# Sample tile's high and low halves side by side in two passes, and the sample tile ahead of the last prompt tile

## The chip, the cores and the metric

One core of a Trainium2 chip runs the whole program. The metric is device microseconds of one execution, as the median of several runs. A 0.2% difference is 3.65 us here.

## The reference

One layer of a decoder is computed in float32 for a prompt of 1024 tokens and for 64 sample tokens (8 sequences of 8 new tokens). Two token mixers run side by side (a convolution module and latent attention); their normalised outputs are joined to a row of 1024 values per token. What the change touches comes after that:

```
x = x + mix @ w_out                                   # 1024 -> 1024
h = rms_norm(x, norm_ffn)
x = x + (silu(h @ w_gate) * (h @ w_up)) @ w_down      # 2816 wide
x = x + sigmoid(rms_norm(x, norm_ple) @ w_ple_gate) * (pe @ w_ple_proj)
```

`pe` is an embedding of 256 values for each token. The outputs are the new `x` of the prompt and of the sample, and the new caches.

## The kernel before

**Tiles.** Tokens are cut into eight prompt tiles of 128 rows (0 to 7) and one sample tile of 64 rows (8, `TILES`; `NS` = 64, `NT` = 9). `x2` holds the residual rows of all nine.

**Split products.** A float32 product is made of three matmuls of fp32r parts: each operand is split into a high part and a low rest, and the three are high by high, high by low, low by high. `split_mm` (L1964 to L1968) issues the three into one PSUM accumulation. In the two stages that the change touches the tokens are the stationary operand (128 x 128 for a prompt tile, 128 x 64 for the sample) and 512 columns of a weight stream past it. A product of one tile with a 1024 x 1024 weight is 8 slices of the inner dimension x 2 halves of the columns x 3 = 48 matmuls.

**Out projection** (`wout`, L2361 and on). Tiles go in the order of `OUT_TILES`: 7, 6, 0 to 5, then the sample. For each, ACT copies the transposed mix into `m_hi` and DVE subtracts it into `m_lo` (`low_m`, L1713). After the matmuls DVE adds the result to `x2` (`residual`, L1757), and the norm follows: a square with its sum on ACT (`nt_act`), the mean on DVE, a power of -1/2 on POOL, the scaling on DVE, eight transposes on TensorE (`h_T`), the gain on DVE (`gain_h`), the high part on ACT and the low part on POOL (`low_h`, L882).

**The first FFN group.** TensorE's list goes straight on from the last tile of the out projection: transposes of the tile before, then the first of three blocks of tokens once the first weights are split. These are copied by ACT (L1299), which waits until the sample's out projection is halfway (`c_wout_half`), and subtracted by DVE (L1865). Block 1 waits for the sample's residual and transposes, and for `low_h` of the tile before the sample; block 2 waits for that of the sample. Eleven groups follow in a loop.

**The last stage** (PLE), for t from 0 to 8. TensorE's list for a tile: the gate product with `w_pg` into PSUM banks 3 and 4 (48 matmuls), the eight transposes of the next tile, the projection of `pe` with `w_pp` into banks 5 and 6 (12 matmuls), two transposes of the next `pe`; then the next tile. DVE's list for a tile: mean and scaling of the next tile, `part_h4` twice (gain, high part, low part; each time half of the inner dimension), then the two closing operations over 1024 columns (L1952: times `pe` product, L1953: plus `x2`), then the low part of `pe`. ACT squares the next tile, makes the sigmoid of banks 3 and 4 (L1368) and copies the high part of `pe`. TensorE's gate product of a tile waits for the sigmoid of the one before and for `part_h4`. SP stores each finished tile.

The orders on each engine are written out by hand and joined by semaphores; each engine runs its own list in order.

Of the kernel before, what the change touches and what calls it, by code (L numbers as in the profile page):

```python
# [18 lines left out]
P = 128  # L19
# [3 lines left out]
NS = NSEQ * TQ  # L23
# [48 lines left out]
OUT_TILES = [7, 6, 0, 1, 2, 3, 4, 5, TILES]  # L72
GATE_AFTER = [1 + max(OUT_TILES.index(t) for t in range(-(-NTOK // P)) if t * P < at + n) for at, n in BLOCKS]
# [38 lines left out]
def build(nc, A, O):  # L112
    ctx = ExitStack()
    with ctx:
# [449 lines left out]
        def _(sp):  # L564
# [140 lines left out]
            for s in range(2):  # L705
                sp.dma_start(p_in[s], pp_v[s]).then_inc(s_(f"p_loaded{s}"), 16)
            sp.dma_start(w_pg[1], pg_v[1]).then_inc(s_("w_pg_loaded1"), 16)
            sp.dma_start(w_pp, A["w_ple_proj"][0].rearrange("(k p) n -> p k n", p=P)).then_inc(s_("w_pg_loaded1"), 16)
            for t in range(NT):
                s = t % 2  # L710
                if t + 2 < NT:
                    sp.wait_ge(s_("ppT_done"), t + 1)
                    sp.dma_start(*((p_in[s], pp_v[t + 2]) if t + 2 < TILES else (p_in[s][0:NS, :], ps_v))).then_inc(s_(f"p_loaded{s}"), 16)
                sp.wait_ge(s_("y_ready"), t + 1)
                if t < TILES:
                    sp.dma_start(yp_v[t], y_out[s]).then_inc(s_(f"y_stored{s}"), 16)
            sp.dma_start(O[1].rearrange("b q n -> (b q) n"), y_out[0][0:NS, :]).then_inc(s_("y_stored0"), 16)

            sp.wait_ge(s_("y_stored0"), 16 * (TILES // 2 + 1))
# [6 lines left out]
        def _(pool):  # L726
# [180 lines left out]
            for t in range(NT):  # L907
                nt_pool(pool, "c", NT + t + 1, rows_of(t), 0)
# [3 lines left out]
        def _(act):  # L912
# [430 lines left out]
            def x_square(t):  # L1343
                if t >= 1:
                    act.wait_ge(s_("c_xT"), NT + t)
                if t == TILES:
                    act.wait_ge(s_("w_low_dve"), 7 + KC + 5)
                nt_act(act, "c", NT + t + 1, x2[0:rows_of(t), t, :], rows_of(t), 0, xn4)

            def high_p(t):  # L1350
                r = rows_of(t)
                act.wait_ge(s_("ppT_done"), t + 1)
                nc.scalar.activation(p_hi_r[:, :, 0:r], ps[:, 2, 0:2 * P].rearrange("p (k c) -> p k c", c=P)[:, :, 0:r], ACT.Copy).then_inc(s_("m_high"), 1)
# [7 lines left out]
            for t in range(NT):  # L1361
                if t + 1 < NT:
                    x_square(t + 1)
                act.wait_ge(s_("pg_done"), t + 1)
                if t >= 1:
                    act.wait_ge(s_("y_ready"), t)
                r = rows_of(t)
                nc.scalar.activation(sg[0:r, :], ps[0:r, 3:5, :].rearrange("p a n -> p (a n)"), ACT.Sigmoid).then_inc(s_("sg_ready"), 1)  # L1368
                if t + 1 < NT:
                    high_p(t + 1)  # L1370
# [3 lines left out]
        def _(dve):  # L1374
# [538 lines left out]
            def part_h4(t, b):  # L1913

                n, k = rows_of(t), slice(4 * b, 4 * b + 4)
                dve.wait_ge(s_("c_xT"), NT + t + 1)
# [4 lines left out]
                nc.vector.tensor_tensor(h4_lo_r[:, k, 0:n], h4_full[:, k, 0:n], h4_hi[:, k, 0:n], ALU.subtract).then_inc(s_("h4_split"), 1)  # L1921

            def low_p(t):
                r = rows_of(t)
                dve.wait_ge(s_("m_high"), 2 * NT + t + 1)
# [14 lines left out]
            for t in range(NT):  # L1940
                r = rows_of(t)
                if t + 1 < NT:
                    m = rows_of(t + 1)
                    nt_dve_mean(dve, "c", NT + t + 2, m, 0)
                    nt_dve_scale(dve, "c", NT + t + 2, x2[0:m, t + 1, :], m, 0, xn4)
                    part_h4(t + 1, 0)
                    part_h4(t + 1, 1)
                dve.wait_ge(s_("sg_ready"), t + 1)
                dve.wait_ge(s_("pp_done"), t + 1)
                if t >= 2:  # L1950
                    dve.wait_ge(s_(f"y_stored{t % 2}"), 16 * (t // 2))
                ch.link(nc.vector.tensor_tensor(sg[0:r, :], sg[0:r, :], ps[0:r, 5:7, :].rearrange("p a n -> p (a n)"), ALU.mult))  # L1952
                nc.vector.tensor_tensor(y_out[t % 2][0:r, :], sg[0:r, :], x2[0:r, t, :], ALU.add).then_inc(s_("y_ready"), 1)  # L1953
                if t + 1 < NT:
                    low_p(t + 1)
# [3 lines left out]
        def _(pe):  # L1959
# [357 lines left out]
            def wout(i, ks):  # L2317
# [3 lines left out]
                for k in ks:  # L2321
# [143 lines left out]
            def p_T(t):  # L2465
                r = rows_of(t)
                pe.wait_ge(s_(f"p_loaded{t % 2}"), 16 * (t // 2 + 1))
                for k in range(PLE // P):
                    last = tr(ps[:, 2, k * P:k * P + r], p_in[t % 2][0:r, k * P:(k + 1) * P], ident[0:r, 0:r])
                last.then_inc(s_("ppT_done"), 1)  # L2470
# [6 lines left out]
            for t in range(NT):  # L2477
                r = rows_of(t)
                if t >= 1:
                    pe.wait_ge(s_("sg_ready"), t)  # L2480
                for k in range(KC):
                    if k % 4 == 0:
                        pe.wait_ge(s_("h4_split"), 2 * t + k // 4 + 1)
                    if t == 0 and k % 2 == 0:
# [3 lines left out]
                    for h in range(2):  # L2488
                        w = slice(h * HALF, (h + 1) * HALF)
                        last = split_mm(ps[0:r, 3 + h, :], left, (right[0][:, w], right[1][:, w]), start=(k == 0), stop=(k == KC - 1))  # L2490
                last.then_inc(s_("pg_done"), 1)
                if t + 1 < NT:
                    nt_pe(pe, "c", NT + t + 2, rows_of(t + 1), xn4, 0)
                pe.wait_ge(s_("ppT_ready"), t + 1)
                if t == 0:
                    pe.wait_ge(s_("w_low_dve"), 7 + KC + 6)
                    pe.wait_ge(s_("dn_evac"), DOWNS * GROUPS)
                else:
                    pe.wait_ge(s_("y_ready"), t)
                for k in range(PLE // P):  # L2500
                    left, right = (p_hi_r[:, k, 0:r], p_lo_r[:, k, 0:r]), (w_pp_hi_r[:, k, :], w_pp_lo_r[:, k, :])
                    for h in range(2):
                        w = slice(h * HALF, (h + 1) * HALF)
                        last = split_mm(ps[0:r, 5 + h, :], left, (right[0][:, w], right[1][:, w]), start=(k == 0), stop=(k == PLE // P - 1))
                last.then_inc(s_("pp_done"), 1)
                if t + 1 < NT:
                    p_T(t + 1)
# [36 lines left out]
```

## Time and profile before

| | |
|---|---|
| Median of 3 runs | 1824.62 us (1824.05 to 1825.17) |
| Profiled execution, its own time | 1825.16 us |
| Its span, first to last instruction | 1823.3 us |
| Mean granted clock of TensorE | 0.990 of full speed |
| TensorE (PE) busy | 1754.5 us, 96% of the span |
| DVE / ACT / POOL busy | 1029.8 / 526.8 / 389.0 us |

PE is the matmul side of TensorE and PEld its weight loads, which overlap it. A matmul's shown duration contains its pipeline, so the distance between starts is what one more of them costs. L with a number is a line of the kernel; a helper's line stands for all of its callers.

### The profile page before, as it was taken

The page shows a single profiled execution, that of the slowest core. Times are in us where ns is not written, and L with a number is a line of the kernel's source. Part 1 is how long each engine was busy: PE and PEld are TensorE (multiplying, and loading weights), DVE is VectorE, ACT ScalarE, POOL GpSimd, SP SyncE. Part 2 cuts the span into 40 slices and gives each one's busy share as a digit, 9 for nine tenths or more (in the row PEclk, how much of TensorE's full clock was granted, in tenths as well). Part 3 has the DMA queues.
Part 4 walks back from the last instruction along what each step waited for, and adds up shares of the span by engine and source line. Part 5 has one row for each costly group of instructions (what it writes and reads, how often), then busy time and mean ns, then how long its engine had stood idle before and what let it go on. Part 6 is the DMA issues. An engine that isn't in the chain of part 4 may idle for free.

```text
span 1823.3 us, 27190 instructions
## 1 busy us (share of the span) xinstructions
PE 1754.5 (96%) x10268; PEld 1555.5 (85%) x10268; DVE 1029.8 (56%) x1675; ACT 526.8 (29%) x1042; POOL 389.0 (21%) x262
## 2 busy tenths in 40 slices
PE   7999899999999999899999999999999999999998
PEld 6999786666888888778899899898898998998886
DVE  5475886775898898856434424324334334244543
ACT  5202355654544444644311111111111111112111
POOL 2204594221555556513200000000000000000000
PEclk9999998999999999999999999999999999999999
DMA  6301000001422222120111111111111111112011
GB/s 200 118 5 42 14 1 0 1 25 32 139 64 54 70 68 70 50 81 1 47 47 47 46 46 46 46 46 46 31 40 45 46 46 46 46 70 78 30 47 39
DMA packets 108947, 91.89 MB, mean 50 GB/s; under 512 B 25571, under 2 KB 97792, under 8 KB 108845
## 3 DMA queue, kind: packets, MB, share of 16 engines
q1 hardware_dynamic: 106851, 89.63, 16.3%
q8 instruction: 57, 0.93, 0.2%
q10 hardware_dynamic: 2002, 1.03, 0.2%
q14 instruction: 37, 0.30, 0.1%
HBM read 84.73 MB, written 6.26 MB: 50 GB/s over the span
## 4 chain that ended last, share of the span: by engine, by line
PE 80%; DVE 7%; POOL 4%; ACT 3%; issue 3%; SPq 2%; DMA 1%; ACTq 0%; POOLq 0%; DVEq 0%
PE ps L1966 22%; PE ps L1968 22%; PE ps L1967 22%; POOL stats L753 2%; PE ps L2378 2%; PE ps L2208 1%; PE ps L538 1%; SPq L626 1%; PE ps L1973 1%; DVE arena L1791 1%; PE ps L2165 1%; DVE arena L1419 1%; PE ps L2270 1%; PE ps L2161 1%; PE ps L2167 1%
## 5 line engine op out<-in xcount | busy, mean ns | idle before, releaser
L1966 PE MATMUL ps<-h_hi,w_hi 128*128 128x384 f32 (+1 forms) x1056 | 346.1, 328 | 0.0
L1967 PE MATMUL ps<-h_lo,w_hi 128*128 128x384 f32 (+1 forms) x1056 | 345.9, 328 | 0.0
L1968 PE MATMUL ps<-h_hi,w_lo 128*128 128x384 f32 (+1 forms) x1056 | 345.9, 328 | 0.0
L1888 DVE TENSOR_TENSOR gate_s<-gate_s,ps 128x384 f32<-128x384 f32 (+1 forms) x66 | 35.1, 532 | 339.1 <-PE ps L1968 339.1
L887 POOL TENSOR_TENSOR arena<-arena,mhalf 128x32 f32<-128x32 f32 x32 | 176.4, 5513 | 128.9 <-DVE arena L1795 128.9
L532 POOL TENSOR_TENSOR stats<-stats,mhalf 128x1 f32<-128x1 f32 (+1 forms) x18 | 9.9, 553 | 888.7 <-DVE stats L522 888.7
L1967 PEld LDWEIGHTS ps<-h_lo,w_hi 128*128 128x128 f32 x1056 | 198.9, 188 | 0.5
L1966 PEld LDWEIGHTS ps<-h_hi,w_hi 128*128 128x128 f32 x1056 | 198.9, 188 | 0.5
L1968 PEld LDWEIGHTS ps<-h_hi,w_lo 128*128 128x128 f32 x1056 | 198.9, 188 | 0.0
L1900 DVE TENSOR_TENSOR arena<-arena,ps 128x512 f32<-128x512 f32 x187 | 128.5, 687 | 122.6 <-PE ps L1968 108.4
L1966 PE MATMUL ps<-cw_hi,pT_hi 128*128 128x288 f32 x512 | 162.0, 316 | 9.9 <-DVE pT_lo L1706 5.6
L1419 DVE SCALAR_TENSOR_TENSOR arena<-arena,tapw 128x1024 f32<-128x1024 f32 x120 | 161.8, 1348 | 1.5
L1967 PE MATMUL ps<-cw_lo,pT_hi 128*128 128x288 f32 x512 | 151.0, 295 | 0.0
L1968 PE MATMUL ps<-cw_hi,pT_lo 128*128 128x288 f32 x512 | 150.9, 295 | 0.0
L1966 PE MATMUL ps<-wd_hi,act 128*128 128x512 f32 x352 | 138.7, 394 | 0.3 <-DVE arena L1900 0.3
L1967 PE MATMUL ps<-wd_lo,act 128*128 128x512 f32 x352 | 137.5, 391 | 0.0
L1968 PE MATMUL ps<-wd_hi,act 128*128 128x512 f32 x352 | 137.4, 390 | 0.0
L1327 ACT ACTIVATE gate_s<-ps 128x384 f32<-128x384 f32 (+1 forms) x66 | 31.1, 473 | 365.2 <-PE ps L1968 365.2
L1178 ACT ACTIVATE arena<-ps 128x512 f32<-128x512 f32 x128 | 76.6, 598 | 123.8 <-PE ps L1968 123.7
L1966 PEld LDWEIGHTS ps<-cw_hi,pT_hi 128*128 128x128 f32 x512 | 96.3, 188 | 15.8 <-DVE pT_lo L1706 9.3
L1791 DVE TENSOR_REDUCE arena<-arena 128x8 f32<-128x512 f32 x128 | 86.5, 681 | 23.8 <-ACT arena L1179 23.1
L1967 PEld LDWEIGHTS ps<-cw_lo,pT_hi 128*128 128x128 f32 x512 | 96.4, 188 | 0.6
(328 smaller groups left out, 3574.5 us busy)
## 6 DMA issues: line engine op xcount, KB each, us to landing
arena<-in_cache_ckv SPq DMA_DIRECT2D x128, 128.0 KB, 2.1
w_raw<-in_w_gate SPq DMA_DIRECT2D x22, 512.0 KB, 4.0
w_raw<-in_w_up SPq DMA_DIRECT2D x22, 512.0 KB, 5.2
arena<-in_x_prompt SPq DMA_DIRECT2D x16, 512.0 KB, 5.3
w_uk<-in_w_down SPq DMA_DIRECT2D x11, 512.0 KB, 3.5
w_uv<-in_w_down SPq DMA_DIRECT2D x11, 512.0 KB, 4.2
gw_raw<-in_w_in SPq DMA_DIRECT2D x8, 512.0 KB, 6.3
w_out<-in_w_out SPq DMA_DIRECT2D x1, 4096.0 KB, 13.5
```

The lines of the kernel that those rows point to most:

```text
L753: return nc.gpsimd.tensor_tensor(out, ms, mhalf[0:ms.shape[0], 0:count], ALU.pow)
L887: nc.gpsimd.tensor_tensor(rstd_k[:, 4 * q:4 * q + 4, :], ms_k[:, 4 * q:4 * q + 4, :], mhalf[:, 0:4 * NH].rearrange("p (g h) -> p g h", h=N ...
L1178: nc.scalar.activation(ksq[n % 2].rearrange("p (a n) -> p a n", a=2), ps[:, bank:bank + 2, kc], ACT.Square)
L1327: nc.scalar.activation(gate_s[:, at:at + n], ps[:, 2 * b, 0:n], ACT.Silu).then_inc(s_("silu_ready"), 1)
L1419: ins = nc.vector.scalar_tensor_tensor(y_of(c), glu[:, c, k:k + SEQ], tapw[:, c, k:k + 1], y_of(c), ALU.mult, ALU.add)
L1791: nc.vector.reduce_sum(ms_k[:, g, :], ksq[g % 2].rearrange("p (h d) -> p h d", d=DN), AXX)\
L1888: ch.link(nc.vector.tensor_tensor(gate_s[:, c], gate_s[:, c], ps[:, 2 * b + 1, 0:n], ALU.mult))
L1900: nc.vector.tensor_tensor(d, d, ps[:, 6 + e % 2, :], ALU.add).then_inc(s_("dn_evac"), 1)
L1966: mm(out, left[0], right[0], start=start, stop=False)
L1967: mm(out, left[0], right[1], start=False, stop=False)
L1968: return mm(out, left[1], right[0], start=False, stop=stop)
L2378: last = mm(ps[h, O_BANK, 0:KL + 1], p_tok[:, g, :], pages[s][:, g, :], start=(g < 2), stop=(g >= NPAGE - 1))
```

## The change

The sample tile's 64 high columns and 64 low columns now lie side by side in one 128-wide stationary operand. Two matmuls replace three: both halves by the weight's high part, both halves by its low part. The rows 0 to 63 of the result come from the high half, the rows 64 to 127 from the low half, and the two are added afterwards (the product low by low, left out before, is now included). This is done in the out projection and in the PLE gate product. In the out projection DVE adds the two halves to `x2` in two operations; in the PLE stage DVE copies rows 64 to 127 to `sg`, adds rows 0 to 63, and ACT's sigmoid runs on `sg` in place. In the PLE stage the sample comes eighth and prompt tile 7 last. TensorE's gate product of tile 7 waits for the two sums (`s_done`), and the sums stand in DVE's list ahead of `part_h4` of tile 7. The last tile's two closing operations and its store are made in halves of 512 columns, the first of which starts when half of the `pe` product is done; for all tiles the `pe` product is now made column half by column half.

```diff
+PLE_TILES = list(range(TILES - 1)) + [TILES, TILES - 1]
...
+                else:
+                    for h in range(2):
+                        w = slice(h * HALF, (h + 1) * HALF)
+                        sp.wait_ge(s_("y_ready"), j + h + 1)
+                        sp.dma_start(yp_v[t][:, w], y_out[s][:, w]).then_inc(s_(f"y_stored{s}"), 16)
...
+                if t == TILES:
+
+                    act.wait_ge(s_("s_done"), 2)
+                    nc.scalar.activation(sg[0:NS, :], sg[0:NS, :], ACT.Sigmoid).then_inc(s_("sg_ready"), 1)
+                else:
+                    act.wait_ge(s_("pg_done"), j + 1)
+                    nc.scalar.activation(sg, ps[:, 3:5, :].rearrange("p a n -> p (a n)"), ACT.Sigmoid).then_inc(s_("sg_ready"), 1)
...
-                nc.vector.tensor_tensor(m_lo_r[:, k, 0:r], ps[:, M_BANK(i) + half, :].rearrange("p (k c) -> p k c", c=P)[:, :, 0:r], m_hi[:, k, 0:r],
+                low = m_hi_r[:, k, NS:P] if r == NS else m_lo_r[:, k, 0:r]
+                nc.vector.tensor_tensor(low, ps[:, M_BANK(i) + half, :].rearrange("p (k c) -> p k c", c=P)[:, :, 0:r], m_hi[:, k, 0:r],
...
-                nc.vector.tensor_tensor(x2[r, t, :], ps[r, OUT[i % 2]:OUT[i % 2] + 2, :].rearrange("p a n -> p (a n)"), x2[r, t, :],
-                                        ALU.add).then_inc(s_("x2_ready"), 1)
+                parts = [slice(0, NS), slice(NS, P)] if t == TILES else [r]
+                for part in parts:
+                    last = nc.vector.tensor_tensor(x2[r, t, :], ps[part, OUT[i % 2]:OUT[i % 2] + 2, :].rearrange("p a n -> p (a n)"), x2[r, t, :], ALU.add)
+                    if part != parts[-1]:
+                        ch.link(last)
+                last.then_inc(s_("x2_ready"), 1)
...
+            def gated(j, h, count):
+
+                t, s = PLE_TILES[j], j % 2
+                r, w = slice(0, rows_of(t)), slice(h[0] * HALF, h[-1] * HALF + HALF)
+                dve.wait_ge(s_("pp_done"), count)
+                ch.link(nc.vector.tensor_tensor(sg[r, w], sg[r, w], ps[r, 5 + h[0]:6 + h[-1], :].rearrange("p a n -> p (a n)"), ALU.mult))
+                nc.vector.tensor_tensor(y_out[s][r, w], sg[r, w], x2[r, t, w], ALU.add).then_inc(s_("y_ready"), 1)
...
+                if t == TILES:
+
+                    dve.wait_ge(s_("pg_done"), j + 1)
+                    dve.wait_ge(s_("y_ready"), j)
+                    ch.link(nc.vector.tensor_copy(sg[0:NS, :], ps[NS:P, 3:5, :].rearrange("p a n -> p (a n)")))
+                    nc.vector.tensor_tensor(sg[0:NS, :], sg[0:NS, :], ps[0:NS, 3:5, :].rearrange("p a n -> p (a n)"), ALU.add).then_inc(s_("s_done"), 1)
+                if j + 1 < NT:
+                    part_h4(j + 1, 0)
+                    part_h4(j + 1, 1)
+                dve.wait_ge(s_("sg_ready"), j + 1)
...
+                if j + 1 < NT:
+                    gated(j, (0, 1), j + 1)
+                    low_p(j + 1)
+                else:
+                    gated(j, (0,), j + 1)
+                    gated(j, (1,), j + 2)
...
+            def pair_mm(out, left, right, start, stop):
+
+                mm(out, left, right[0], start=start, stop=False)
+                return mm(out, left, right[1], start=False, stop=stop)
...
+                        if r == NS:
+                            last = pair_mm(ps[:, OUT[i % 2] + h, :], m_hi_r[:, k, :], (wo_hi_r[k][:, h * HALF:(h + 1) * HALF], wo_lo_r[:, k, h * HALF:(h + 1) * HALF]),
+                                           start=(k == 0), stop=(k == KC - 1))
+                            continue
...
+                if j >= 1 and PLE_TILES[j - 1] == TILES:
+                    pe.wait_ge(s_("s_done"), 2)
+                elif j >= 1:
+                    pe.wait_ge(s_("sg_ready"), j)
...
+                        if t == TILES:
+                            last = pair_mm(ps[:, 3 + h, :], h4_hi_r[:, k, :], (right[0][:, w], right[1][:, w]), start=(k == 0), stop=(k == KC - 1))
...
+                    if h == 1 or j == NT - 1:
+                        last.then_inc(s_("pp_done"), 1)
```

## Rows read from the trace of the kernel before

**Rows 1.** The page, chain that ended last, shares of the span by engine.

```profile
PE 80%; DVE 7%; POOL 4%; ACT 3%; issue 3%; SPq 2%; DMA 1%; ACTq 0%; POOLq 0%; DVEq 0%
```

**Rows 2.** Windows: stretch and length, busy us (count) of PE, PEld, DVE, ACT, POOL, clock, DMA.

```profile
884.20:895.40 11.20, 11.20 (x52) 6.60 (x51) 5.29 (x7) 4.01 (x4) 2.91 (x2) 1.00 0.01 1
...
1788.10:1799.20 11.10, 11.10 (x50) 9.01 (x49) 4.50 (x7) 1.42 (x3) 0.53 (x1) 1.00 0.12 49
...
1803.40:1814.50 11.10, 11.10 (x50) 6.51 (x49) 2.54 (x3) 0.28 (x1) 0.00 (x0) 1.00 0.12 47
```

**Rows 3.** Timeline of PE, sample's out projection: start, duration in us, engine, line, operation.

```profile
884.22 0.47 PE L1966 MATMUL ps<-wo_hi,m_hi 128*64 128x512 f32 x1
...
895.15 0.39 PE L1968 MATMUL ps<-wo_hi,m_lo 128*64 128x512 f32 x1
...
896.17 0.42 PE L1966 MATMUL ps<-h_hi,w_hi 128*128 128x384 f32 x1
```

**Rows 4.** Timelines of ACT, DVE, POOL and PE around the first FFN group.

```profile
890.10 1.92 ACT L1299 ACTIVATE w_hi<-w_raw 128x2048 fp32r<-128x2048 f32 x1 [4.06 <-PE ps L1968]
...
892.05 2.29 DVE L1865 TENSOR_TENSOR w_lo<-w_raw,w_hi 128x2048 fp32r<-128x2048 f32 x1 [3.97 <-ACT w_hi L1299]
895.58 1.22 DVE L1766 TENSOR_TENSOR arena<-ps,arena 64x1024 f32<-64x1024 f32 x1 [1.24 <-PE ps L1968]
...
893.04 3.55 POOL L882 TENSOR_TENSOR h_lo<-h_full,h_hi 128x1024 fp32r<-128x1024 f32 x1 [6.19 <-ACT h_hi L1231]
...
900.53 2.40 POOL L882 TENSOR_TENSOR h_lo<-h_full,h_hi 128x1024 fp32r<-128x1024 f32 x1 [1.74 <-ACT h_hi L1231]
...
905.33 0.44 PE L1966 MATMUL ps<-h_hi,w_hi 128*128 128x384 f32 x1
```

**Rows 5.** Timelines of PE, PEld and DVE in the last stage, tiles 6, 7, sample.

```profile
1784.40 1.04 PE L538 MATMUL ps<-ident,arena 128*128 128x128 f32 x8
...
1785.48 0.69 DVE L1919 TENSOR_TENSOR h_full<-ps,gcol 128x512 f32<-128x512 f32 x1 [7.14 <-PE ps L538]
...
1786.66 0.69 DVE L1921 TENSOR_TENSOR h_lo<-h_full,h_hi 128x512 fp32r<-128x512 f32 x1
...
1788.19 0.48 PE L1966 MATMUL ps<-w_pg_hi,h_hi 128*128 128x512 f32 x1
...
1792.57 0.74 DVE L527 TENSOR_SCALAR arena<-arena,stats 64x1024 f32<-64x1024 f32 x1 [0.65 <-POOL stats L532]
...
1800.28 0.19 PEld L1967 LDWEIGHTS ps<-w_pp_lo,p_hi 128*128 128x128 f32 x1
...
1803.39 0.44 PE L1966 MATMUL ps<-w_pg_hi,h_hi 128*64 128x512 f32 x1
...
1803.67 0.13 PEld L1968 LDWEIGHTS ps<-w_pg_hi,h_lo 128*64 128x64 f32 x1
...
1814.27 0.39 PE L1968 MATMUL ps<-w_pg_hi,h_lo 128*64 128x512 f32 x1
```

**Rows 6.** Groups by line and shape, DVE copies: count, busy us, mean ns, idle before.

```profile
L1621 DVE COPY arena<-ps 128x512 f32<-128x512 f32 x32 | 21.9, 684 | 0.9 <-PE ps L2181 0.8
...
L1936 DVE COPY arena<-arena 64x512 f32<-64x512 f32 x1 | 0.4, 423 | 0.0
```

**Rows 7.** Timeline of the end: sigmoid, last matmul, closing operation, store.

```profile
1814.70 1.02 ACT L1368 ACTIVATE arena<-ps 64x1024 f32<-64x1024 f32 x1 [10.93 <-PE ps L1968]
...
1817.03 0.40 PE L1968 MATMUL ps<-w_pp_hi,p_lo 128*64 128x512 f32 x1
1817.52 1.21 DVE L1952 TENSOR_TENSOR arena<-arena,ps 64x1024 f32<-64x1024 f32 x1 [11.55 <-issue]
...
1820.01 0.51 SPq L717 DMA_DIRECT2D out<-arena  x1
```

**Rows 8.** Windows, columns as in Rows 2: two stretches in which PE idles.

```profile
768.00:770.00 2.00, 0.42 (x2) 0.02 (x1) 1.97 (x3) 2.00 (x4) 2.00 (x1) 1.00 0.37 33
...
216.00:220.00 4.00, 1.00 (x9) 0.87 (x8) 3.93 (x10) 0.00 (x0) 1.97 (x3) 0.76 0.00 0
```

More of the change, by code:

```diff
@@ L705, in _ @@
             for s in range(2):
-                sp.dma_start(p_in[s], pp_v[s]).then_inc(s_(f"p_loaded{s}"), 16)
+                sp.dma_start(p_in[s], pp_v[PLE_TILES[s]]).then_inc(s_(f"p_loaded{s}"), 16)
             sp.dma_start(w_pg[1], pg_v[1]).then_inc(s_("w_pg_loaded1"), 16)
             sp.dma_start(w_pp, A["w_ple_proj"][0].rearrange("(k p) n -> p k n", p=P)).then_inc(s_("w_pg_loaded1"), 16)
[L709 to L715, printed above, removed]
-                    sp.dma_start(yp_v[t], y_out[s]).then_inc(s_(f"y_stored{s}"), 16)
-            sp.dma_start(O[1].rearrange("b q n -> (b q) n"), y_out[0][0:NS, :]).then_inc(s_("y_stored0"), 16)
-            sp.wait_ge(s_("y_stored0"), 16 * (TILES // 2 + 1))
+            for j, t in enumerate(PLE_TILES):
+                s = j % 2
+                if j + 2 < NT:
+                    after = PLE_TILES[j + 2]
+                    sp.wait_ge(s_("ppT_done"), j + 1)
+                    sp.dma_start(*((p_in[s], pp_v[after]) if after < TILES else (p_in[s][0:NS, :], ps_v))).then_inc(s_(f"p_loaded{s}"), 16)
+                if t == TILES:
+                    sp.wait_ge(s_("y_ready"), j + 1)
+                    sp.dma_start(O[1].rearrange("b q n -> (b q) n"), y_out[s][0:NS, :]).then_inc(s_(f"y_stored{s}"), 16)
+                elif j < NT - 1:
+                    sp.wait_ge(s_("y_ready"), j + 1)
+                    sp.dma_start(yp_v[t], y_out[s]).then_inc(s_(f"y_stored{s}"), 16)
+                else:
[3 more added lines that the diff above has]
+                        sp.dma_start(yp_v[t][:, w], y_out[s][:, w]).then_inc(s_(f"y_stored{s}"), 16)
+            sp.wait_ge(s_("y_stored0"), 16 * (TILES // 2 + 2))
             sp.wait_ge(s_("y_stored1"), 16 * (TILES // 2))
@@ L906, in _ @@
             low_h(NT - 1)
-            for t in range(NT):
-                nt_pool(pool, "c", NT + t + 1, rows_of(t), 0)
+            for j, t in enumerate(PLE_TILES):
+                nt_pool(pool, "c", NT + j + 1, rows_of(t), 0)
         @block.scalar
@@ L1360, in _ @@
             act.wait_ge(s_("dn_evac"), DOWNS * GROUPS)
[L1361 to L1370, printed above, removed]
+            for j, t in enumerate(PLE_TILES):
+                if j + 1 < NT:
+                    x_square(j + 1)
+                if j >= 1:
+                    act.wait_ge(s_("y_ready"), j)
+                if t == TILES:
[5 more added lines that the diff above has]
+                if j + 1 < NT:
+                    high_p(j + 1)
         @block.vector
@@ L1920, in part_h4, with low_p @@
                 ch.link(nc.vector.tensor_copy(h4_hi_r[:, k, 0:n], h4_full[:, k, 0:n]))
[L1921 to L1925, printed above, removed]
+                low = h4_hi_r[:, k, NS:P] if t == TILES else h4_lo_r[:, k, 0:n]
+                nc.vector.tensor_tensor(low, h4_full[:, k, 0:n], h4_hi[:, k, 0:n], ALU.subtract).then_inc(s_("h4_split"), 1)
+            def low_p(j):
+                r = rows_of(PLE_TILES[j])
+                dve.wait_ge(s_("m_high"), 2 * NT + j + 1)
                 nc.vector.tensor_tensor(p_lo_r[:, :, 0:r], ps[:, 2, 0:2 * P].rearrange("p (k c) -> p k c", c=P)[:, :, 0:r], p_hi[:, :, 0:r],
                                         ALU.subtract).then_inc(s_("ppT_ready"), 1)
+            def gated(j, h, count):
[4 more added lines that the diff above has]
+                nc.vector.tensor_tensor(y_out[s][r, w], sg[r, w], x2[r, t, w], ALU.add).then_inc(s_("y_ready"), 1)
             with ch.loop(GROUPS - 1, 12) as g:
@@ L1939, in _ @@
             nc.vector.tensor_tensor(w_pp_lo_r, w_pp, w_pp_hi, ALU.subtract).then_inc(s_("w_low_dve"), 1)
[L1940 to L1955, printed above, removed]
+            for j, t in enumerate(PLE_TILES):
+                if j + 1 < NT:
+                    after = PLE_TILES[j + 1]
+                    m = rows_of(after)
+                    nt_dve_mean(dve, "c", NT + j + 2, m, 0)
+                    nt_dve_scale(dve, "c", NT + j + 2, x2[0:m, after, :], m, 0, xn4)
+                if t == TILES:
[3 more added lines that the diff above has]
+                    nc.vector.tensor_tensor(sg[0:NS, :], sg[0:NS, :], ps[0:NS, 3:5, :].rearrange("p a n -> p (a n)"), ALU.add).then_inc(s_("s_done"), 1)
+                if j + 1 < NT:
+                    part_h4(j + 1, 0)
+                    part_h4(j + 1, 1)
+                dve.wait_ge(s_("sg_ready"), j + 1)
+                if j >= 2:
+                    dve.wait_ge(s_(f"y_stored{j % 2}"), 16 * (j // 2))
+                if j + 1 < NT:
+                    gated(j, (0, 1), j + 1)
[3 more added lines that the diff above has]
+                    gated(j, (1,), j + 2)
         @block.tensor
@@ L2474, in _ @@
             group(GROUPS - 1, False, True)
-            for t in range(NT):
+            for j, t in enumerate(PLE_TILES):
                 r = rows_of(t)
-                if t >= 1:
-                    pe.wait_ge(s_("sg_ready"), t)
+                if j >= 1 and PLE_TILES[j - 1] == TILES:
+                    pe.wait_ge(s_("s_done"), 2)
+                elif j >= 1:
+                    pe.wait_ge(s_("sg_ready"), j)
                 for k in range(KC):
                     if k % 4 == 0:
-                        pe.wait_ge(s_("h4_split"), 2 * t + k // 4 + 1)
-                    if t == 0 and k % 2 == 0:
+                        pe.wait_ge(s_("h4_split"), 2 * j + k // 4 + 1)
+                    if j == 0 and k % 2 == 0:
                         pe.wait_ge(s_("w_low_dve"), 7 + KC + k // 2 + 1)
@@ L2489, in _ @@
                         w = slice(h * HALF, (h + 1) * HALF)
-                        last = split_mm(ps[0:r, 3 + h, :], left, (right[0][:, w], right[1][:, w]), start=(k == 0), stop=(k == KC - 1))
+                        if t == TILES:
+                            last = pair_mm(ps[:, 3 + h, :], h4_hi_r[:, k, :], (right[0][:, w], right[1][:, w]), start=(k == 0), stop=(k == KC - 1))
+                        else:
+                            last = split_mm(ps[0:r, 3 + h, :], left, (right[0][:, w], right[1][:, w]), start=(k == 0), stop=(k == KC - 1))
                 last.then_inc(s_("pg_done"), 1)
[L2492 to L2495, printed above, removed]
+                if j + 1 < NT:
+                    nt_pe(pe, "c", NT + j + 2, rows_of(PLE_TILES[j + 1]), xn4, 0)
+                pe.wait_ge(s_("ppT_ready"), j + 1)
+                if j == 0:
                     pe.wait_ge(s_("w_low_dve"), 7 + KC + 6)
@@ L2498, in _ @@
                 else:
[L2499 to L2507, printed above, removed]
+                    pe.wait_ge(s_("y_ready"), j)
+                left = [(p_hi_r[:, k, 0:r], p_lo_r[:, k, 0:r]) for k in range(PLE // P)]
+                for h in range(2):
+                    w = slice(h * HALF, (h + 1) * HALF)
+                    for k in range(PLE // P):
+                        last = split_mm(ps[0:r, 5 + h, :], left[k], (w_pp_hi_r[:, k, w], w_pp_lo_r[:, k, w]), start=(k == 0), stop=(k == PLE // P - 1))
+                    if h == 1 or j == NT - 1:
+                        last.then_inc(s_("pp_done"), 1)
+                if j + 1 < NT:
+                    p_T(j + 1)
 _INS = ["x_prompt", "x_sample", "cache_ckv", "cache_kpe", "state_conv", "page_table", "p_prompt", "p_sample",
```

28 lines of the change are left out of this document (15 added, 13 removed).

## The prediction

> **What bounds the kernel now.** I read the chain that ended last first: four fifths of it are TensorE [rows 1]. Then the windows of the stages that the change touches: in each PE is busy from end to end at a granted clock of 1.00 [rows 2], which is the 2.4 GHz level. So time is won here by taking matmuls away, as long as nobody else becomes late, and the work is to find who is next. For that I read the timelines of all engines at the three joints: the first FFN group [rows 3, 4], the passage from one tile to the next in the last stage [rows 5], and the end [rows 7].
>
> **What it removes.** In the out projection the sample's 48 matmuls start at 884.22 and the last of them at 895.15 [rows 3]: 10.93 / 47 = 0.2326 us each. 16 fall away: 3.72 us. In the PLE gate product they run from 1803.39 to 1814.27 [rows 5]: 10.88 / 47 = 0.2315 us, so 16 are 3.70 us. Together 7.42 us.
>
> The 64 matmuls that stay get a stationary operand of 128 columns instead of 64. Its load takes 0.19 instead of 0.13 us [rows 5]. The spacing does not show it: a prompt tile and the sample tile both put 50 matmuls into 11.10 us [rows 2]. I take nothing; the upper bound is 64 x 0.06 = 3.8 us, if no load were covered. The Trainium skill speaks against the change here ("TensorE: Matmul & The Clock Gate", section "LDWEIGHTS (loading the stationary operand)"): a load's time goes with its columns, at P / 1.2 ns. An estimate by that page is 53 ns more for each load and 3.4 us in 64, if they showed. The trace agrees that the load grows, and the window rows show it covered.
>
> **What waits at the first FFN group.** TensorE would now reach it at 896.17 - 3.72 = 892.45. The first weights must be split by then. Their copy on ACT starts 0.30 after the halfway point of the sample's product (884.22 + 24 x 0.2326 = 889.80; row 890.10 [rows 4]). Half is now 16 matmuls, so it starts at 884.22 + 3.72 + 0.30 = 888.24, ends 1.92 later at 890.16, and DVE's subtraction takes 2.29 more, to 892.48. With about 0.05 for the signal TensorE starts at 892.55: a wait of 0.10 us. Before, it had 896.17 - 894.34 = 1.8 us to spare, because only 16 x 0.2326 / 2 of the saving goes in ahead of the halfway point.
>
> DVE then adds the sample's two halves to x2: a second operation of 1.22 us and a gap of 0.03 [rows 4]. Queued behind it on DVE are the mean, the gain of the tile before and the scaling; ACT's square and POOL's power and low part wait for those; TensorE's block 1 waits for them all. DVE's first residual can start when its subtraction ends, at about 892.40 instead of 895.58, so this chain moves by -3.18 + 1.25 = -1.93: the low part of the tile before (900.53 + 2.40 = 902.93) ends at 901.00. TensorE would want it at 905.33 - 3.62 = 901.71 [rows 4]. So 0.7 us hides the second residual, and I take nothing. If that cover goes, for example because POOL's low part takes 3.55 as it does beside the DVE subtraction instead of 2.40 [rows 4], the wait is 0.4 us. The sample's own transposes and block 2 come later by the length of a block and have more room. After that the groups are a loop bound by TensorE, and the saving is carried through.
>
> **What waits in the last stage.** Let T be the start of tile 7's transposes, just after the sample's 32 gate matmuls. What TensorE does until the next gate product takes 1788.19 - 1784.40 = 3.79 us [rows 5]; it has the same 8 + 12 + 2 instructions here. On DVE, before: gain, high and low part of the first half run from 1785.48 to 1787.35, 1.87 us, and are ready 0.84 us ahead of need. Now the two sums come first. The sigmoid in the same place starts 0.43 after the start of the last gate matmul [rows 5, 7], which is T + 0.20. The copy of 64 x 1024 from PSUM is shown nowhere. A copy of 128 x 512 from PSUM takes 0.684 [rows 6] and an operation over 1024 columns from PSUM 1.21 [rows 7], so I take 1.22; lower bound 2 x 0.423 = 0.85, the SBUF copy that moves rows 64 to 127 to rows 0 to 63 [rows 6], upper bound 2 x 0.684 = 1.37. With a gap of 0.03 and the add of 1.21 the sums are done at T + 2.66, and the first half of tile 7 at T + 4.5. TensorE gets it at T + 4.55: a stall of 0.76 us (bounds 0.39 and 0.91). The named wait, for the sums themselves, is over at T + 2.7 and costs nothing; it is the halves queued behind the sums that are late. The second half, 1.8 us later, has 24 matmuls or 5.6 us of room.
>
> Tile 7's scaled rows are needed at T. Before, they were ready at 1793.31, 5.1 after the gate product's start [rows 5]; that product is now 7.4 long, so 2.3 us remain. The sample's closing operations run behind `part_h4` on DVE, by about T + 9; TensorE needs them only after tile 7's gate product, at T + 15. ACT's sigmoid on SBUF is off the path. SP and POOL get the same instructions in another order, all with a tile's time (15 us) to spare.
>
> **The end.** Before, 1820.01 - 1817.03 = 2.98 us lie between the start of the last matmul and the store [rows 7]. Now the first half's multiply starts 6 matmuls earlier: L - 1.39 + 0.49 = L - 0.90 (the 0.49 is row 1817.52 less row 1817.03). The sigmoid is over by then (start of the last gate matmul 12 x 0.2315 = 2.78 before L, plus 0.43, plus 1.02: L - 1.33). Operations over 512 columns take 0.69 [rows 5], so the first half ends at L + 0.51; the second half's two follow at once, to L + 1.92, and the store goes out at L + 1.95. Saved: 1.03 us. The tile has 128 rows instead of 64, but half the columns: the second store is 256 KB as before, so I take its landing as equal. If it queued wholly behind the first, which goes out 1.4 us earlier, the end would be about 0.5 us later than before; if landing were shorter, 0.4 us more is won. So -1.4 to +0.5.
>
> **The sum.** -3.72 + 0.10 - 3.70 + 0.76 - 1.03 = -7.59 us. Against the profiled execution's own 1825.16 (its span 1823.3 and 1.9 around it) that is 1817.57. The median of the runs lies 0.54 below that execution, so I predict 1817.0 (-0.42%). A measurement here can tell about 0.2%, 3.65 us, from no change.
>
> **The rivals.**
> - *The first FFN group gives the out projection's share back.* The first split weights or POOL's low part come late by what was saved. For: the margins shrink to nothing and to 0.7 us. Against: the chain would have to be 4.3 us longer than worked out. Up to 3.6 lost: 1820.6.
> - *The wider weight loads show.* +3.8: 1820.8. Against: the two windows with 50 matmuls each.
> - *No difference that can be told* (1821.0 to 1828.3): both stages give back most of the saving, for instance the rival above together with sums that take twice as long (stall 3.2, the end as before): about 1824.
> - *Slower: the clock falls at the stall.* PE idle for most of two microseconds at 768 kept 1.00; at 216 to 220, with 1.00 busy of 4.00 us, the mean was 0.76 [rows 8], so part of it was at the lower level of 1.2 GHz. If the stall ahead of tile 7 grew past the first of these towards 3 us, the 60 matmuls behind it could run at twice 0.2325: 13.9 us more, 1831. From about 48 slow ones on it ends slower than now by 0.2%. Against: the stall is forecast at 0.76, less than half of an idle time that left the clock alone. The Trainium skill states this as a rule ("TensorE: Matmul & The Clock Gate", Part 1): an idle TensorE is throttled to the lower level. The two window rows agree with it, and by that rule a stall of this size changes nothing.
>
> **How the numbers follow.** The forecast 0.74; the FFN group gives back 0.10; loads show 0.05; no difference 0.07; clock 0.04. The forecast's own range is 1815.8 (best bounds and 0.5 for the spread of runs) to 1818.8 (worst bounds of stall, cover and store). To hold 8 in 10 I reach to 1820.2, into the first rival. Faster by over 0.2% (below 1821.0): 0.74 + 0.10 and half of the load's 0.05, 0.87. Same 0.09, slower 0.04.
>
> **What would show it.** 32 matmuls at the old spacing in each of the sample's two stages; the first FFN matmul some 3.6 us earlier; one PE wait of 0.4 to 0.9 us ahead of tile 7's gate product, released by DVE's low part (L1921 before); store of the last half some 2 us after the last matmul's start. Wrong would be: a spacing above 0.24 us, PE waiting on POOL's low part in block 1, a stall above 1.5 us, or a clock below 1.00 in the last 20 us.

## The result, and the profile after

| | before | after |
|---|---|---|
| Median of 5 runs each | 1824.62 us (1821.9 to 1834.5) | 1816.8 us (1813.3 to 1821.7) |
| Ratio, 95% interval | | 0.9948 [0.9928, 0.9969] |
| Profiled execution / its span | 1825.16 / 1823.3 us | 1813.33 / 1811.5 us |

The kernel became faster, by more than the 0.2% that a measurement can tell. The median after lies 0.2 us from the predicted 1817.0. The ratio puts the time lower: 0.9948 x 1824.62 = 1815.1, which is 0.7 us below the predicted range's low end of 1815.8.

The span fell by 11.8 us. To see where, I cut it at four starts that both traces have: the sample's out projection (t0), the first FFN matmul (F), the last matmul (L), the end of the span.

| | before | after | difference | predicted |
|---|---|---|---|---|
| start of the span to t0 | 884.22 | 880.99 | -3.23 | 0 |
| t0 to F | 11.95 | 8.37 | -3.58 | -3.62 |
| F to L | 920.86 | 917.85 | -3.01 | -2.94 |
| L to the end | 6.27 | 4.29 | -1.98 | -1.03 |

The first row lies ahead of all changed code; the experiments come back to it. Behind t0 8.57 us were won, where 7.59 were forecast, and nearly all of the difference is in the last row. (The end of a span is printed to 0.1 us, so the last row holds to about 0.05.)

**The out projection.** TensorE's timeline after, from the sample's first matmuls to the second block of the FFN (start, duration in us, engine, line, operation; its answer to [rows 3]):

```profile
880.99 0.48 PE L2009 MATMUL ps<-wo_hi,m_hi 128*128 128x512 f32 x1
881.31 0.39 PE L2010 MATMUL ps<-wo_lo,m_hi 128*128 128x512 f32 x1
...
888.27 0.40 PE L2010 MATMUL ps<-wo_lo,m_hi 128*128 128x512 f32 x1
...
889.36 0.45 PE L2003 MATMUL ps<-h_hi,w_hi 128*128 128x384 f32 x1
...
898.54 0.44 PE L2003 MATMUL ps<-h_hi,w_hi 128*128 128x384 f32 x1
```

The weight operand is 128*128 now, and from 881.31 to 888.27 there are 30 steps of 0.2320 us, where the 46 steps behind the first were 0.2309 before (884.53 to 895.15): the wider loads cost about a thousandth of a microsecond a step, 0.03 in all. Block 1 starts 898.54 - 889.36 = 9.18 behind block 0; before it was 905.33 - 896.17 = 9.16 [rows 3, 4]. So the second residual is covered. The other engines there (the bracket is the idle time before an instruction and what ended it; the answer to [rows 4]):

```profile
885.06 1.92 ACT L1308 ACTIVATE w_hi<-w_raw 128x2048 fp32r<-128x2048 f32 x1 [2.26 <-PE ps L2010]
887.01 2.29 DVE L1884 TENSOR_TENSOR w_lo<-w_raw,w_hi 128x2048 fp32r<-128x2048 f32 x1 [2.17 <-ACT w_hi L1308]
889.22 2.47 DVE L1783 TENSOR_TENSOR arena<-ps,arena 64x1024 f32<-64x1024 f32 x2
895.55 2.41 POOL L891 TENSOR_TENSOR h_lo<-h_full,h_hi 128x1024 fp32r<-128x1024 f32 x1 [1.87 <-ACT h_hi L1240]
```

DVE's split weights end at 887.01 + 2.29 = 889.30, TensorE goes on at 889.36. POOL's low part ends at 897.96, 0.58 ahead of block 1; forecast were 0.7.

**The last stage.** TensorE and DVE from the sample's gate product to that of tile 7 (the answer to [rows 5]):

```profile
1781.37 0.50 PE L2009 MATMUL ps<-w_pg_hi,h_hi 128*128 128x512 f32 x1
...
1788.65 0.39 PE L2010 MATMUL ps<-w_pg_lo,h_hi 128*128 128x512 f32 x1
1788.88 1.03 PE L539 MATMUL ps<-ident,arena 128*128 128x128 f32 x8
1789.08 1.23 DVE L1979 COPY arena<-ps 64x1024 f32<-64x1024 f32 x1 [3.62 <-PE ps L2010]
1790.34 1.21 DVE L1980 TENSOR_TENSOR arena<-arena,ps 64x1024 f32<-64x1024 f32 x1
1791.48 0.68 DVE L1939 TENSOR_TENSOR h_full<-ps,gcol 128x512 f32<-128x512 f32 x1
...
1792.65 0.69 DVE L1942 TENSOR_TENSOR h_lo<-h_full,h_hi 128x512 fp32r<-128x512 f32 x1
...
1793.49 0.47 PE L2003 MATMUL ps<-w_pg_hi,h_hi 128*128 128x512 f32 x1 [0.60 <-DVE h_lo L1942]
```

With T = 1788.88 the copy starts at T + 0.20 and takes 1.23, the add 1.21, and tile 7's product starts at T + 4.61. Without a stall it takes 3.79 [rows 5], so the stall is 0.82. The bracket names DVE's low part, not the sums: it is the work queued behind them that is late. (0.60 is PE's idle time as shown; its last short transposes also end 0.2 later in their modelled ends.)

**The end.** From the last matmul on (the answer to [rows 7]):

```profile
1807.21 0.39 PE L2005 MATMUL ps<-w_pp_hi,p_lo 128*128 128x512 f32 x1
1807.70 0.68 DVE L1955 TENSOR_TENSOR arena<-arena,ps 128x512 f32<-128x512 f32 x1
1807.81 1.66 SPq L726 DMA_DIRECT2D out<-arena  x2
1808.42 0.69 DVE L1956 TENSOR_TENSOR arena<-arena 128x512 f32<-128x512 f32 x1
```

With L = 1807.21 the last addition ends at L + 1.90. Its counterpart before:

```profile
1818.76 1.22 DVE L1953 TENSOR_TENSOR arena<-arena 64x1024 f32<-64x1024 f32 x1
```

It ended at L + 2.95 (L was 1817.03 [rows 7]); 1.05 is won there. From there to the end of the span it is 2.39 us now and was 3.32, another 0.93. The DMA issues say what it is (KB each, median us from issue to landing), first before, then after:

```profile
out<-arena SPq DMA_DIRECT2D x1, 256.0 KB, 2.9
```

```profile
out<-arena SPq DMA_DIRECT2D x2, 256.0 KB, 2.0
```

Each of these stores moves 256 KB: before from 64 partitions with 4 KB each, after from 128 with 2 KB each. The second of the two after also lands in 2.0, so it did not queue behind the first. What its bytes do, in tenths of a microsecond from the issue of the last store (GB/s in each tenth; first before, from 1820.01, then after, from 1809.14, where the first three values are the end of the store ahead):

```profile
GB/s 0 0 0 0 0 0 0 0 0 0 0 246 287 164 205 246 205 82 369 164 82 369 164 41 0 0 0 0 0 0 0 0 0 0 0 0 0 0 0 0
```

```profile
GB/s 410 348 82 0 0 0 0 0 205 451 389 369 348 389 369 103 0 0 0 0 0 0 0 0 0 0 0 0 0 0 0 0 0 0 0 0 0 0 0 0
```

Before, they began to move in the 12th tenth and took 13, at about 200 GB/s; after, they began in the 9th and took 8, at about 330. So about 0.3 us of the 0.93 is an earlier start, and about 0.6 a higher rate.

### The profile page after: what moved, and what is told of

Read it like the earlier page. It is cut to its first block, busy times and chain, and to the rows that moved or that the text cites. A ratio compares the mean times of both kernels' runs of the same rounds, so it can differ in the third digit from the quotient of the medians.

```text
span 1811.5 us, 27133 instructions
## 1 busy us (share of the span) xinstructions
PE 1742.9 (96%) x10236; PEld 1550.7 (86%) x10236; DVE 1033.6 (57%) x1680; ACT 527.2 (29%) x1042; POOL 389.2 (21%) x262
## 3 DMA queue, kind: packets, MB, share of 16 engines
q10 hardware_dynamic: 2002, 1.03, 0.2%
## 4 chain that ended last, share of the span: by engine, by line
PE 80%; DVE 7%; POOL 4%; ACT 3%; issue 3%; SPq 2%; DMA 1%; ACTq 0%; POOLq 0%; DVEq 0%
PE ps L2003 22%; PE ps L2005 22%; PE ps L2004 22%; POOL stats L762 2%; PE ps L2424 2%; PE ps L2250 1%; PE ps L539 1%; SPq L627 1%; PE ps L2015 1%; DVE arena L1810 1%; PE ps L2207 1%; DVE arena L1433 1%; PE ps L2312 1%; PE ps L2203 1%; PE ps L2209 1%
```

## The experiments

**Theory.** The size is a sum of four independent terms: out projection, gate product, stall, end; the end's extra comes from the last store leaving 128 partitions instead of 64; the first row of the table is not the change's. **Rivals:** the extra at the end is overlap of two stores, or shorter operations; the cut of 3.23 ahead of t0 is a gain of the change (other code, other placement); the stall has another cause than the sums.

**One part alone (e1, e2, e3).** e1 is the kernel before with only the out projection's pairs:

```diff
+                low = m_hi_r[:, k, NS:P] if r == NS else m_lo_r[:, k, 0:r]
...
+                parts = [slice(0, NS), slice(NS, P)] if t == TILES else [r]
...
+                            last = pair_mm(ps[:, OUT[i % 2] + h, :], m_hi_r[:, k, :], ...
```

> Only the out projection's part of the change; the last stage as before. My account: 16 matmuls of 0.2326 us less and about 0.1 us of waiting, so the distance from the first matmul of the sample's out projection to the first FFN matmul falls from 11.95 us by 3.6, and everything behind it stays as before: 3.6 us faster in time (ratio 0.998). Rival 1, the first FFN group gives the gain back: the time moves by less than 1 us, and PE waits in block 1 or for the split weights. Rival 2, the change gains more than was counted because the earlier start also shortens the FFN: the distance from the first FFN matmul to the end falls too, by 1 us or more.

e2 is the changed kernel without these lines, so the last stage's part alone.

> Only the last stage's part (pair of matmuls, new order, halves at the end); the out projection as before. My account: -3.7 for 16 matmuls, +0.8 for the stall ahead of tile 7, -2.0 at the end: 4.9 us faster (ratio 0.9973), and the distance up to the last stage as before. Rival, the part ahead of the change was faster by cause of the change: the first matmul of the sample's out projection comes some 3 us earlier than in the kernel before in this run too, and the time falls by 8 us or more.

e3 is e2 with the sample's gate product in three matmuls again and without the sums, so the order of tiles and the halved end alone:

```diff
-                low = h4_hi_r[:, k, NS:P] if t == TILES else h4_lo_r[:, k, 0:n]
+                low = h4_lo_r[:, k, 0:n]
...
-                if j >= 1 and PLE_TILES[j - 1] == TILES:
-                    pe.wait_ge(s_("s_done"), 2)
-                elif j >= 1:
+                if j >= 1:
                     pe.wait_ge(s_("sg_ready"), j)
```

> Only the new order and the halves at the end: the sample's product stays at three matmuls, in the out projection and in the last stage. My account: no stall ahead of tile 7, PE's work as before, and the distance from the start of the last matmul to the end of the span falls from 6.27 to 4.3 us: 2.0 us faster (ratio 0.9989). Of that 1.0 is the closing work in halves and 0.9 the landing of the last store, 256 KB from 128 rows instead of 64. Rival, the end is as I forecast it, with a store that lands as before: 1.0 us faster. Rival, the new order itself costs: not faster, with a PE wait around the sample.

**Unchanged copies** of the kernel after (a_again) and before (b_again1, b_again2) tell what repeats.

> The changed kernel once more. Account: the distance from the sample's first out matmul to the end of the span is 930.5, within 0.3; the ratio of times comes nearer to 0.9953 (8.6 us) than to 0.9935 (the 11.8 us between the two profiled executions), because the other 3.2 us lie ahead of the changed code. Rival, the change makes the part ahead faster as well: the first matmul of the sample's out projection comes at 881 again, and the ratio is 0.994 or below.

> The kernel before once more, for its profile. Account, the 3.2 us that the changed kernel's profiled execution gained ahead of the changed code are spread between executions of the same code: the sample's out projection starts somewhere between 881 and 893 us here too, later where the granted clock from 280 to 340 us is lower, and the distance from there to the end is 939.1, within 0.3. Rival, the kernel before always starts it at 884 or later, and the distance behind it varies as well.

> The same kernel a third time, with the same expectations: distance 939.1 within 0.3, start anywhere from 881 to 893.

Measured, with the same cuts:

| | t0 | t0 to F | F to L | L to end | t0 to end | median us | ratio, 95% interval |
|---|---|---|---|---|---|---|---|
| before | 884.22 | 11.95 | 920.86 | 6.27 | 939.08 | | |
| b_again1 | 883.33 | 11.95 | 920.87 | 6.25 | 939.07 | 1824.24 (one) | |
| b_again2 | 882.57 | 11.96 | 920.86 | 6.31 | 939.13 | 1823.49 (one) | |
| after | 880.99 | 8.37 | 917.85 | 4.29 | 930.51 | 1816.8 | 0.9948 [0.9928, 0.9969] |
| a_again | 882.66 | 8.37 | 917.86 | 4.31 | 930.54 | 1818.12 | 0.9961 [0.9941, 0.9982] |
| e1 | 881.24 | 8.38 | 920.67 | 6.31 | 935.36 | 1821.62 | 0.998 [0.9969, 0.9991] |
| e2 | 881.74 | 11.95 | 918.02 | 4.29 | 934.26 | 1820.26 | 0.9968 [0.9954, 0.9983] |
| e3 | 892.58 | 11.95 | 920.86 | 4.31 | 937.12 | 1823.77 | 0.9987 [0.9972, 1.0002] |

The ratios are against runs of the kernel before made beside each: a median of 1825.43 us for e1 to e4 and of 1825.06 for a_again.

What follows: behind t0 a kernel repeats within 0.06 us, so the terms can be read there to a tenth. e1 gives -3.72, e2 -4.82, and their sum, -8.54, is what a_again gives: the parts are independent. e3 alone gives -1.96, all of it at the end, so e2's other -2.86 are the gate product and the stall. e1's F to L also shows 0.19 won inside the first FFN group, which I had at nothing.

t0, on the other hand, lay anywhere from 880.99 to 892.58 in the twelve profiled executions of this study, though all of them run the same code up to it, but for the place where the sample's low part is written. Copies of one kernel differ by up to 1.7, and the kernels with the old out projection (881.74 to 892.58) overlap those with the new one (880.99 to 889.96). The windows of the execution with the earliest and the one with the latest t0 (stretch and length, busy us (count) of PE, PEld, DVE, ACT, POOL, granted clock, DMA share, GB/s), after and e3:

```profile
280.00:300.00 20.00, 17.23 (x107) 12.78 (x107) 11.23 (x21) 9.67 (x13) 6.24 (x9) 0.92 0.00 1
300.00:340.00 40.00, 36.17 (x206) 24.29 (x204) 28.41 (x39) 26.43 (x61) 19.39 (x12) 1.00 0.00 1
```

```profile
280.00:300.00 20.00, 17.25 (x77) 11.40 (x76) 11.82 (x20) 8.06 (x10) 8.25 (x10) 0.71 0.00 1
300.00:340.00 40.00, 37.53 (x185) 28.20 (x186) 20.78 (x32) 23.38 (x55) 9.81 (x6) 0.85 0.00 1
```

In e3 the granted clock is far below 1.00 here, and 206 matmuls against 185 are counted in the second stretch. The latest starts belong to the lowest clocks. One DVE instruction ahead of that stretch and one behind it, each in after and in e3, show how much of the delay arises there:

```profile
287.02 0.65 DVE L1444 TENSOR_REDUCE arena<-arena 128x16 f32<-128x496 f32 x1
346.29 0.96 DVE L1619 TENSOR_REDUCE stats<-ps 128x1 f32<-128x768 f32 x1 [0.74 <-PE ps L2211]
```

```profile
289.12 0.65 DVE L1440 TENSOR_REDUCE arena<-arena 128x16 f32<-128x496 f32 x1
358.00 0.96 DVE L1615 TENSOR_REDUCE stats<-ps 128x1 f32<-128x768 f32 x1 [0.74 <-PE ps L2196]
```

e3 is 2.10 us late at the first and 11.71 at the second, so 9.61 of its 11.59 us come in between. The clock is not the only source: the execution of e5 had 0.97 in both stretches and t0 at 883.40; it was 1.99 us late at the first of these instructions and 1.98 at the second, so most of its delay is older. So 3.23 us of the profiled difference are the luck of two executions, not the change; why the clock falls in some of them stays open.

**The sums half by half (e4).** The sample's gate product makes one half of the columns first, so that copy and add of that half run while TensorE makes the other:

```diff
-                    ch.link(nc.vector.tensor_copy(sg[0:NS, :], ps[NS:P, 3:5, :]...
+                    for h in range(2):
+                        dve.wait_ge(s_("pg_done"), j + h + 1)
+                        w = slice(h * HALF, (h + 1) * HALF)
+                        ch.link(nc.vector.tensor_copy(sg[0:NS, w], ps[NS:P, 3 + h, :]))
+                        last = nc.vector.tensor_tensor(sg[0:NS, w], sg[0:NS, w], ps[0:NS, 3 + h, :], ALU.add)
...
+                    for h in range(2):
+                        for k in range(KC):
...
+                            last = pair_mm(ps[:, 3 + h, :], h4_hi_r[:, k, :], ...
+                        last.then_inc(s_("pg_done"), 1)
```

> The changed kernel with the sample's gate product made column half by column half, and the two sums of the first half made while the second half is on TensorE. My account, the stall ahead of tile 7 is the two sums over 1024 columns ahead of part_h4 on DVE: only the sums over 512 columns (0.69 + 0.69) stay behind the last matmul, tile 7's first half is ready at T + 3.45, before TensorE is at T + 3.79, and the stall of 0.8 us is gone: 0.8 us faster than the changed kernel, with the same end. Rival, the stall is the wait for something else (the transposes, the signal): it stays at 0.6 or more.

Its timeline, DVE and PE, from the second half's sums on:

```profile
1793.33 1.03 PE L539 MATMUL ps<-ident,arena 128*128 128x128 f32 x8
...
1793.59 0.69 DVE L1981 COPY arena<-ps 64x512 f32<-64x512 f32 x1 [2.25 <-PE ps L2015]
1794.32 0.68 DVE L1982 TENSOR_TENSOR arena<-arena,ps 64x512 f32<-64x512 f32 x1
...
1797.09 0.48 PE L2008 MATMUL ps<-w_pg_hi,h_hi 128*128 128x512 f32 x1
```

T to tile 7's product is 1797.09 - 1793.33 = 3.76: the stall is gone. t0 to the end is 929.77, 0.74 less than after. So, to within 0.1 us, the stall was the time of the sums. The time is 1816.49 us, 0.9957 [0.994, 0.9974] of before, not to be told from after. By the trace it is the best version of the study.

**The end in one piece (e5).** The last tile is closed over all 1024 columns and stored with one transfer of 512 KB from 128 partitions:

```diff
+                    sp.dma_start(yp_v[t], y_out[s]).then_inc(s_(f"y_stored{s}"), 16)
...
-                    gated(j, (0,), j + 1)
-                    gated(j, (1,), j + 2)
+                    gated(j, (0, 1), j + 2)
```

> The changed kernel, but the last tile's two closing operations over all 1024 columns after the whole product with w_pp, and one store of 512 KB. Account: the store is issued 2.98 us after the start of the last matmul, as in the kernel before, and lands in about 2.6 us, as the other stores of 512 KB do: the distance from the last matmul to the end is about 5.9 us, 1.6 more than in the changed kernel. Rival, the whole end was won by the halves: as in the kernel before, 6.3. Rival, the halves win only their own 1.0 us: 5.3.

```profile
1809.61 0.39 PE L2002 MATMUL ps<-w_pp_hi,p_lo 128*128 128x512 f32 x1
1810.13 1.22 DVE L1953 TENSOR_TENSOR arena<-arena,ps 128x1024 f32<-128x1024 f32 x1 [9.89 <-PE ps L2002]
1811.39 1.22 DVE L1954 TENSOR_TENSOR arena<-arena 128x1024 f32<-128x1024 f32 x1
1812.64 0.34 SPq L724 DMA_DIRECT2D out<-arena  x1
```

```profile
out<-arena SPq DMA_DIRECT2D x1, 512.0 KB, 2.6
```

L to the end is 6.09, 1.80 more than after: the last addition ends at L + 3.00, 1.10 later than after, and the larger store makes the other 0.70. The store of twice as many bytes from 128 partitions landed in 2.6 us, faster than the 2.9 of the 256 KB from 64. This is one execution (1817.46 us).

**Stores of several shapes (e7).** This kernel leaves out parts of the outputs of tiles 1 to 4, so that stores of other shapes stand in the middle of the last stage:

```diff
+                    rows = {1: slice(0, 64), 3: slice(64, P), 4: slice(0, 64)}.get(t, slice(0, P))
+                    cols = {2: slice(0, HALF), 4: slice(0, HALF)}.get(t, slice(0, DM))
+                    sp.dma_start(yp_v[t][rows, cols], y_out[s][rows, cols]).then_inc(s_(f"y_stored{s}"), 16)
```

> The changed kernel, but of four prompt tiles only a part is stored, the rest of these tiles is left out: tile 1 its rows 0 to 63 (256 KB in rows of 4 KB), tile 2 its columns 0 to 511 (256 KB, 128 rows of 2 KB), tile 3 its rows 64 to 127, tile 4 rows 0 to 63 and columns 0 to 511 (128 KB). Account, a store from 64 partitions moves at about half the rate of one from 128: 256 KB from 64 rows land in 2.9 us like the sample's last store before, 256 KB from 128 rows in 2.0. Rival, it is the 4 KB rows or the place at the end of the program: all of 256 KB land alike. The time of the whole is as the changed kernel's.

Its DMA issues in four windows, tiles 1 to 4 in that order:

```profile
out<-arena SPq DMA_DIRECT2D x1, 256.0 KB, 3.1
...
out<-arena SPq DMA_DIRECT2D x1, 256.0 KB, 2.0
...
out<-arena SPq DMA_DIRECT2D x1, 256.0 KB, 3.0
...
out<-arena SPq DMA_DIRECT2D x1, 128.0 KB, 2.2
```

256 KB from rows 0 to 63 take 3.1 us, from rows 64 to 127 3.0, from all 128 rows 2.0; 128 KB from 64 rows 2.2. Bytes per row don't decide it: with 2 KB rows, 256 KB from 128 rows land no later than 128 KB from 64. Nor does the place at the end of the program: in the middle of the stage the landings are those of the end, to 0.2 us, though a load of 128 KB runs beside each of these stores (64 KB beside that of tile 4). The time of this kernel, 1822.28 us, is late by its t0 of 889.96; from t0 to the end it took 930.5, as after.

So the end's extra 0.93 comes with the store's partitions. The Trainium skill has a rule on the rate ("SBUF — State Buffer", section "Door 1: The DMA port swizzle (why `[64,N]` ≈ `[32,N]`)"): the bandwidth of a DMA depends on how many of the 16 ports its partitions reach, and rows 0 to 63 or 64 to 127 reach 8. The 3.0 to 3.1 against 2.0 us agree with it in direction, for both halves alike, and so do the two rates at the end, about 200 and 330 GB/s, though the lower is three fifths of the higher and not half. The earlier start of the bytes, about 0.3 us, is not in that rule. A part of it may be the issue itself, which is shown with 0.51 us for the store from 64 partitions [rows 7] and with 0.34 for that of e5 from 128; no run separates it.

**The copy three times (e6),** which stretches the stall:

```diff
-                    ch.link(nc.vector.tensor_copy(sg[0:NS, :], ...
+                    for _ in range(3):
+                        ch.link(nc.vector.tensor_copy(sg[0:NS, :], ...
```

> The changed kernel with the copy of rows 64 to 127 made three times, one after the other. Account, every operation ahead of tile 7's halves on DVE goes to TensorE's stall: 2 x 1.25 more, so the gate product of tile 7 starts 4.61 + 2.5 = 7.1 us after its transposes start, and the distance from the sample's first out matmul to the end is 933.0. Rival, the clock falls at a stall of that length: the granted clock in the last 20 us is below 1.00 and up to 60 matmuls run at 0.43 us, up to 12 us more on top.

PE's timeline at the stall's end, and windows behind it (columns as above):

```profile
1799.46 0.77 PE L2004 MATMUL ps<-w_pg_hi,h_hi 128*128 128x512 f32 x1 [3.12 <-DVE h_lo L1942]
```

```profile
1796.00:1800.00 4.00, 0.88 (x4) 0.59 (x3) 3.86 (x7) 1.32 (x2) 0.00 (x0) 0.81 0.00 0
1800.00:1804.00 4.00, 4.00 (x11) 3.11 (x10) 3.74 (x5) 0.00 (x0) 0.00 (x0) 0.50 0.01 4
1804.00:1808.00 4.00, 4.00 (x16) 3.20 (x15) 0.00 (x0) 0.00 (x0) 0.00 (x0) 0.83 0.31 66
```

```profile
1800.02 0.63 PE L2005 MATMUL ps<-w_pg_lo,h_hi 128*128 128x512 f32 x1
...
1805.14 0.49 PE L2005 MATMUL ps<-w_pg_lo,h_hi 128*128 128x512 f32 x1
```

Two more copies add 2.52 us of stall, as the chain on DVE says. But t0 to the end is 935.76, 5.25 more than after. The other 2.7 is the clock: after 3.12 us of idle PE it is granted 0.50, the 1.2 GHz level, and the twelve steps from 1800.02 to 1805.14 take 0.427 us each; from 1805.46 on they take 0.232 again. So the rival "the clock falls" is a real mechanism, but its price was set too high: 14 slow matmuls and not 60, at 0.427 and not twice 0.2325. With the 0.60 us of idle PE that the change has, the clock stayed at 1.00 (1790 to 1811 us in after). This too is one execution (1821.97 us).

## Where the prediction was right, and where it failed

- *16 matmuls of the out projection, -3.72, and the wait for split weights, +0.10.* Right: -3.65 plus 0.07, read as t0 to F, -3.58. The halfway point, and so the split, moved by half the saving as worked out.
- *The wider weight loads at nothing.* Right to a tenth of a microsecond: with the first step left out on both sides, a step went from 0.2309 to 0.2320 us in the out projection and from 0.2304 to (1788.65 - 1781.37 - 0.33) / 30 = 0.2317 in the gate product. An estimate by the Trainium skill's figure for the load ("TensorE: Matmul & The Clock Gate", section "LDWEIGHTS (loading the stationary operand)") is 3.4 us for 64 loads, had they shown; the trace shows them covered but for these 0.07 us.
- *The second residual at nothing.* Right: 0.58 us of cover left, block 1 at the same distance.
- *The first FFN group otherwise at nothing.* 0.19 off: e1 won that much there. Before, two steps in the first down product (947.01 to 947.63) took 0.32 and 0.30 us; the same two take 0.22 and 0.23 after. Why stays open.
- *16 matmuls of the gate product, -3.70, and the stall, +0.76.* Right: the matmuls' starts span 7.28 us where they spanned 10.88, so -3.60; the stall measured 0.82, the copy 1.23 where I took 1.22, and e4 removed it.
- *The end, -1.03.* This is the step that failed. Its first part, the closing operations in halves, was right: L + 1.90 for a forecast of L + 1.92. Its second part, "the second store is 256 KB as before, so I take its landing as equal", was wrong: 2.0 us against 2.9. The measured -1.98 lies outside its bounds of -1.4 to +0.5. The landing was sized by its bytes alone; that the old store came from 64 partitions and the new one from 128 stood in the text and was given no term, and the 0.4 allowed for a shorter landing had no row behind it: 0.93 was measured. Nor did the two halves queue behind each other, which was the worse end.
- *The range.* Its low end allowed 0.5 us for the spread of runs, from three runs that lay 1.1 us apart. Runs spread over 8 to 13 us, and t0 alone over 11.6. Put on the sum, the end's 0.95 leads to 1816.1, inside the range; the ratio's 1815.1 is reached only with about 1 us of such spread on top, and a_again, 0.9961, lies on the other side of 1816.1. The size that the traces show behind t0 is 8.6 us, 0.47%, and both intervals hold it. So the median's 0.2 us from the forecast is luck, as is the ratio's last microsecond.
- *Left open:* what makes the clock fall in some executions between 280 and 340 us, and what else moves t0 by up to 2 us ahead of that.

## What to carry to other kernels

Read a small change from distances between starts that lie behind the first changed instruction: here they repeat within 0.06 us, while whole times spread over 8 to 13. A sum that has to come between two products costs by what is queued behind it on its engine, and making the product half by half takes that away without another instruction for TensorE. If a kernel ends on a store, let the last tile be one that fills all 128 partitions, and close it in halves of the columns.

## What was not expected of the hardware

- A store of 256 KB landed in 2.0 us from 128 partitions and in 2.9 to 3.1 from 64, with either half of the partitions; 512 KB from 128 took 2.6. At the end of the program the bytes from 64 partitions moved at about 200 GB/s against 330, and began to move 0.3 us later.
- After 3.12 us in which PE was idle, the next matmuls of 512 columns came at 0.427 us each, 1.84 times the usual 0.232, until the clock was back: 2.7 us in all. An idle of 0.60 us cost nothing beyond itself.
- The same code reached t0 at 880.99 to 892.58 us in twelve executions, the latest with a granted clock of 0.71 and 0.85 in stretches where the earliest had 0.92 and 1.00.
